# First pair of gate/up products: VectorE's sums placed between the preparations of the second pair's operands

### What is the reference?

```
h = modulate(rms_norm(x, g_pre_ffn), sh2, sc2)
f = (jax.nn.silu(h @ w_gate) * (h @ w_up)) @ w_down
x = x + gt2[:, None] * rms_norm(f, g_post_ffn)
```

### What does the change do?

`combine` is cut into three functions with the same instructions in the same order: `combine_c11` (the first sum), `combine_c2` (the next two sums) and `combine_c12` (the last sum and the two scalings). For the first pair alone they are placed between the preparations of the second pair's operands. The first turn of the loop is written out ahead of it; from the second pair on `combine` is called as before, and the order of the loop is the same.

```diff
-            def combine(i):
+            def combine_c11(i):
                 p1 = vbuf[:, 1, :].unsqueeze(1).to_broadcast([P, 2, HX])
...
                 v.tensor_tensor(gbuf[:, 0:2, :], p1, lg[:, :, 0:HX], ALU.add).then_inc(u2_c11, 1)
+
+            def combine_c2(i):
...
                 v.tensor_tensor(up[:, :, :], u3, pj4[:, 0:2, 0:HX], ALU.add).then_inc(c21_c22, 1)
+
+            def combine_c12(i):
+
                 v.wait_ge(st_full, made(i, 6))
...
-            for i in range(N_PAIR):
+            def combine(i):
+
+                combine_c11(i)
+                combine_c2(i)
+                combine_c12(i)
+
+            operand_rest(1, 0)
+            operand_rest(1, 1)
+            combine_c11(0)
+            weight_sum(1, 2)
+            operand_rest(1, 2)
+            combine_c2(0)
+            weight_sum(1, 3)
+            combine_c12(0)
+            for i in range(1, N_PAIR):
                 more = i + 1 < N_PAIR
-                if i:
+                if i > 1:
                     combine(i - 1)
-                    operand_rest(i, N_PROD - 1)
-                if more and i:
+                operand_rest(i, N_PROD - 1)
+                if more:
                     weight_sum(i + 1, 0)
                     weight_sum(i + 1, 1)
                 if more:
                     operand_rest(i + 1, 0)
-                if i:
-                    v.wait_ge(up_ready, i)
-                    f_made(i + 1, gt, up)
+                v.wait_ge(up_ready, i)
+                f_made(i + 1, gt, up)
                 if more:
                     operand_rest(i + 1, 1)
                     weight_sum(i + 1, 2)
...
```

More of the change, by code:

```diff
@@ L1952, in rest_of_f @@
                     v.tensor_tensor(fl[t][:, :], fx[t][:, :], fh[t][:, :].bitcast(F32), ALU.subtract).then_inc(f_lo, 1)
-            def combine(i):
+            def combine_c11(i):
                 p1 = vbuf[:, 1, :].unsqueeze(1).to_broadcast([P, 2, HX])
-                u3 = p1
-                u2 = gbuf[:, 0, :].unsqueeze(1).to_broadcast([P, 2, HX])
                 v.wait_ge(p1_out, i + 1)
@@ L1961, in combine @@
                 v.tensor_tensor(gbuf[:, 0:2, :], p1, lg[:, :, 0:HX], ALU.add).then_inc(u2_c11, 1)
+            def combine_c2(i):
+                u3 = vbuf[:, 1, :].unsqueeze(1).to_broadcast([P, 2, HX])
+                u2 = gbuf[:, 0, :].unsqueeze(1).to_broadcast([P, 2, HX])
                 v.wait_ge(st_full, made(i, 4))
```

### What does the profiler show before the change?

How to read it: one execution, slowest core, us unless ns; L and a number is a source line. 1 busy time by engine, 2 the same in 40 slices (tenths; PEclk the granted TensorE clock), 3 DMA queues, 4 the chain that set the end, 5 groups by cost and what they waited for, 6 DMA issues and landing times. The chain is left out here.

```text
span 935.1 us, 17134 instructions
## 1 busy us (share of the span) xinstructions
PE 881.9 (94%) x6488; PEld 853.3 (91%) x6488; DVE 662.7 (71%) x1225; ACT 460.1 (49%) x882; POOL 346.6 (37%) x192
## 2 busy tenths in 40 slices
PE   3988999999998999999999998999999999999995
PEld 1688998999998989999999898999999999999994
DVE  4765878888777576289995899999999999000006
ACT  4665445556557555354445754444444447222221
POOL 2123007446464231136564223344444330554350
PEclk9899999999999999999999999999999999999998
DMA  9854054673566214458676012222222222222212
GB/s 365 328 165 118 1 144 128 172 198 96 152 188 208 82 54 143 186 170 301 233 244 210 36 46 91 91 91 90 91 91 91 91 77 93 94 88 67 94 32 102
DMA packets 41650, 124.93 MB, mean 134 GB/s; under 512 B 5792, under 2 KB 10912, under 8 KB 41184
## 3 DMA queue, kind: packets, MB, share of 16 engines
q1 hardware_dynamic: 36800, 115.59, 38.3%
q10 hardware_dynamic: 4768, 8.24, 2.5%
HBM read 101.43 MB, written 10.33 MB: 120 GB/s over the span
## 5 line engine op out<-in xcount | busy, mean ns | idle before, releaser
L1401 POOL TENSOR_TENSOR wlo<-raw,whi 128x1024 fp32r<-128x1024 f32 x53 | 128.9, 2434 | 257.5 <-ACT whi L964 252.1
L2068 PE MATMUL pj<-hh,whi 128*128 128x288 f32 x544 | 123.6, 309 | 4.9 <-POOL wlo L1401 2.5
L2068 PE MATMUL pj<-hh,wlo 128*128 128x288 f32 x544 | 116.4, 295 | 0.0
L2068 PE MATMUL pj<-hl,whi 128*128 128x288 f32 x544 | 115.9, 295 | 0.0
L1454 POOL TENSOR_TENSOR op_lo<-ssum,op_hi 128x512 fp32r<-128x512 f32 x40 | 52.0, 1321 | 143.9 <-PE pj L2315 127.3
L2068 PEld LDWEIGHTS pj<-hh,whi 128*128 128x128 f32 x544 | 86.2, 190 | 7.7 <-issue 3.0
L2016 DVE RECIPROCAL rstd<-rms 128x288 f32<-128x288 f32 x2 | 3.9, 1953 | 122.0 <-ACT rms L1225 122.0
L1289 ACT ACTIVATE op_hi<-ssum 128x512 fp32r<-128x512 f32 x80 | 50.6, 632 | 79.7 <-DVE ssum L1809 60.4
L2068 PEld LDWEIGHTS pj<-hh,wlo 128*128 128x128 f32 x544 | 87.2, 188 | 0.0
L2068 PEld LDWEIGHTS pj<-hl,whi 128*128 128x128 f32 x544 | 87.2, 188 | 0.0
L1463 POOL TENSOR_TENSOR dlo<-rawd,dhi 128x1408 fp32r<-128x1408 f32 x14 | 47.2, 3369 | 82.9 <-ACT dhi L1349 82.9
(11 more groups left out here) (295 smaller groups left out, 2798.6 us busy)
## 6 DMA issues: line engine op xcount, KB each, us to landing
raw<-in_w_s SPq DMA_DIRECT2D x54, 512.0 KB, 5.0
sraw<-in_w_s SPq DMA_DIRECT2D x40, 512.0 KB, 4.4
rawa<-in_w_col SPq DMA_DIRECT2D x32, 512.0 KB, 5.0
rawd<-in_w_d SPq DMA_DIRECT2D x16, 704.0 KB, 4.1
kz<-tw SPq DMA_DIRECT2D x40, 208.0 KB, 4.6
raw<-in_w_ada SPq DMA_DIRECT2D x16, 512.0 KB, 10.2
g_raw<-gz ACTq DMA_DIRECT2D x16, 288.0 KB, 4.4
gate<-g_raw SPq DMA_DIRECT2D x8, 576.0 KB, 6.1
```

What stands on the lines that cost most here:

```text
L1401: pool.tensor_tensor(rest, raw_of(c), whole.bitcast(F32), ALU.subtract).then_inc(w_lo, 1)
L2068: ins = mm(pj[tile % 2][:, h, 0:HALF], w[:, slot(c), b:b + P], x[:, kc, h * HALF:(h + 1) * HALF], start=(kc == first and w is whi and x is ...
```

### What were the times without the change?

| what | value |
|---|---|
| median of the timed runs | 935.97 us |
| the profiled execution's own time | 936.94 us |
| its span in the profile | 935.1 us |
| TensorE matmul busy | 881.9 us (94%) |
| VectorE busy | 662.7 us (71%) |
| VectorE busy from 562 to 772 us (rounds of the pairs) | 204.0 of 210 us |
| GpSimd busy from 562 to 772 us | 80.8 of 210 us |
| granted TensorE clock, 549 to 562 us | 1.00 |
| granted TensorE clock, 562 to 572 us | 0.83 |
| granted TensorE clock, 572 to 584 us | 1.00 |

### Did it help?

Run time went down by 0.5%.

The changed kernel takes 931.66 us (median; 930.76 to 931.99) where the kernel before took 936.46 us beside it (935.33 to 937.0). The ratio is 0.995 with a 95% interval of 0.9933 to 0.9967, so 3.1 to 6.3 us are gained, about 0.5%. The profiled execution took 931.98 us, its span is 930.2 us.

What follows compares the result with a forecast made beforehand. TensorE was taken to set the pace: 4.6 us removed, about 1.7 us of waiting back one pair later, leaving 2.9 us, or 1.2 with a slowed clock. Likeliest gain 1.2 us, so 934.8 us, range 932.6 to 937.2.

Steps and rivals of the forecast that it cites:

- the other side of the sum: At the next pair's first sum: TensorE waits about 1.7 us again, leaving 2.9 us gained, or 1.2 if the clock slows.
- The late first sum costs 4.6 us: Before the second pair's second product: TensorE idles 2.91 us, then 24 matmuls take 4.94 us instead of 3.25; both vanish.
- VectorE is no earlier at the next pair's first sum: VectorE does the same instructions almost without a gap; its next first sum stays at 573.13 to 573.88 us.
- The forecast's 1.68: The wait expected at TensorE behind the next pair's first sum, given in the prediction as about 1.7 us.
- The new wait slows the clock for as long as it lasts: Behind TensorE's new wait one pair later: slow matmuls cut the gain from 2.9 to 1.2 us.
- the other branch: At TensorE's new wait one pair later: the clock stays high and 2.9 us of gain are left.
- GpSimd, earlier relative to VectorE, costs VectorE one more collision of 1.1 us: On VectorE before 573 us: one more instruction slowed beside GpSimd, 1.1 us, taking most of what is left.
- the sum of 1.2 us: The likeliest net gain over the whole kernel, 1.2 us, as the wait moves one round on more than it disappears.
- the sum of 1.78 us: A VectorE weight sum in the kernel before that took 1.78 us beside GpSimd instead of 0.69.
- In a later phase VectorE meets GpSimd in every round: Later phase: 0.2 us uncovered in each of 18 rounds, 3.6 us against 1.2 gained; slower by over 0.2% had chance 0.21.

### Why was the prediction wrong in its size?

The forecast was 934.8 us, 1.2 us less than before, in a range of 932.6 to 937.2. Measured were 931.66 us, below the range. The cause of the gain is the one that was named: the first pair's first sum (`combine_c11(0)`), which frees TensorE's banks for the second pair's second product, came so late that TensorE stood idle for 2.91 us and then ran slowly, and standing early it takes away 4.65 us. What failed is the other side of the sum. The forecast let 1.7 us of waiting and 1.7 us of slow matmuls come back one pair later; there the wait was 0.81 us and the matmuls behind it were not slow.

- *The late first sum costs 4.6 us, 2.91 of waiting and 1.69 of slow matmuls behind it.* Right. From the last matmul of the second pair's first product to the second matmul of its fourth, TensorE took 568.77 - 560.61 = 8.16 us before and 562.66 - 559.15 = 3.51 us after, 4.65 us less. With this one sum alone moved forward, and all else in the old order, the kernel took 931.98 us against 935.75. With the sum left late and the wait filled with 20 matmuls whose results nobody reads it took 933.55 us, also against 935.75: the clock stayed at 1.00 and 1.45 us were saved from there to the down projection, so the slow matmuls follow from the idle time.
- *VectorE is no earlier at the next pair's first sum, so about 1.7 us of waiting come back there.* The wait did come back there, but it was 0.81 us. This is the first mis-sized term. From the second product's remainder (`operand_rest(1, 1)`) to the next pair's first sum VectorE went through the same instructions in 13.76 us where it had needed 14.79. Beside GpSimd it lost 1.10 + 1.07 us on two instructions before (1.78 and 1.75 instead of 0.68), and 0.72 + 0.61 us now (1.40 instead of 0.68, 1.37 instead of 0.76); the other 0.19 us is the start of the instruction behind the early sum, 0.66 us after it, where the sum that reads its result followed 0.85 us after it before. The forecast's 1.68 less this 1.03, and 0.15 us from the end of the sum to TensorE's start, make 0.80. The place of the sum is what matters: with it alone moved forward VectorE needed 13.48 us, with it two places later 13.72, and in the old order with the wait filled 14.84. The sums with a PSUM input kept 0.74 to 0.76 us beside GpSimd in all of these orders, which fits that an early sum beside GpSimd's work leaves fewer instructions for it to hold up.
- *The new wait slows the clock for as long as it lasts.* It did not, and this is the second mis-sized term, 1.7 us in the sum and nothing in the trace. After 0.81 us of idle time the granted clock stayed at 1.00, and so it did after 1.24 us with the first sum standing two places later in VectorE's order; behind 2.91 us it was 0.66 in the five microseconds from 565 us. The prediction had the other branch too, 2.9 us of gain with the clock high, and chose against it.
- *GpSimd, earlier relative to VectorE, costs VectorE one more collision of 1.1 us.* This was named but is not in the sum of 1.2 us. GpSimd was earlier: it started 1.97 us ahead of VectorE's next first sum, that of the second pair, and 0.58 us behind it before. But it was GpSimd that was held up: two of its instructions took 4.45 us there while VectorE's stayed at 0.68 us each. The Trainium skill, "SBUF — State Buffer", section "Who interferes with whom", says that a VectorE instruction with two SBUF inputs contends with a GpSimd instruction that reads SBUF, and that the order of issue decides who blocks. The trace agrees with the first: the weight sum and the scaling, with two SBUF inputs, took 1.40 and 1.37 us beside GpSimd. The second does not settle it here: three VectorE instructions that started after GpSimd's at 568.67 us still took 0.68 us each, and GpSimd waited. The prediction took the direction of one collision (the sum of 1.78 us) for a rule.
- *In a later phase VectorE meets GpSimd in every round, and the time becomes 938.4 us.* It does meet GpSimd, as it did before (there the second scaling took 1.85 us); now it is the first scaling, with 1.48 to 1.51 us in the next rounds and up to 1.87 late in the phase. But TensorE waits for nothing in the rounds behind the third pair. VectorE's first sums came 10.92 us apart there at first (570.64, 581.56, 592.48), where TensorE's rounds take 588.11 - 576.82 = 11.29, so VectorE caught up.

The account: 4.65 us taken away, 0.81 back at the next pair, 0.19 at the start of the down projection, which leaves 3.65; from the second pair's first product to the down projection the two traces show 3.54. The timed gain is 4.8 us with an interval of 3.1 to 6.3. The profiles differ by a further 1.46 us ahead of the changed instructions, where five traces with the same program up to there reach the same matmul between 558.01 and 560.61 us.

### What carries over to other kernels?

An engine that is busy without a gap still has an order, and an instruction that frees another engine's buffer should stand first when that engine is about to ask for it; what the move takes from the later round has to be priced there, as a wait that may be much shorter than the one removed. A wait of TensorE can cost twice, the second time as slow matmuls behind it: here the wait of 2.91 us did and the one of 0.81 us did not, so the new wait has to be priced without taking the slow stretch over from the old one. When VectorE and GpSimd both read SBUF, read from the trace which of the two is held up in the new order before a collision is put on the critical engine's bill.

### What did the hardware show that was not expected?

In four rounds of the changed kernel GpSimd did not get its turn between VectorE's instructions with two SBUF inputs, although these started after its own. Its first remainder, which takes 1.28 us alone, took 3.19, 2.88, 2.53 and 2.17 us, from 568.67, 579.91, 591.20 and 602.49 us. Less 1.28 us, each fits a real start within 0.1 us of VectorE's next sum with a PSUM input (570.64, 581.56, 592.48, 603.43). This is no rule: in the kernel before a remainder of GpSimd's started at 559.19 us beside one weight sum and took 1.59 us, and it was VectorE's next weight sum that took 1.78 us. What decides between the two is not shown.

TensorE's granted clock stayed at 1.00 after waits of 0.81 and 1.24 us and fell after one of 2.91 us, each in one trace. The fall came late: TensorE had been at work again for 1.6 us when its matmuls slowed to 0.24 us from start to start, and 3.1 us later they were back at 0.13.
